# Where the decoder kernel copies the old key and value caches: gate and up phases or down phases of the feed-forward layer

## The chip, the cores and the metric

The kernel runs on one core of a Trainium2 chip. The metric is the device time of one execution in microseconds (us); of the kernel before there are three timed runs and one profiled execution. The engines named below are PE (matmul, and PEld for its weight loads), DVE (vector), ACT (scalar), POOL (general purpose; here it starts some of the DMAs) and SP (starts most of the DMAs). DMAs that SP starts run in queue q1, those that POOL starts in queue q0; both queues are worked off by the same 16 DMA engines.

## The reference, cut to what matters

One layer of a hybrid decoder is computed for a prompt of 2048 tokens and for 8 sample sequences of 4 new tokens each: attention with three dilated windows, a state-space mixer, an output projection, and a SwiGLU feed-forward layer. The feed-forward layer is

```python
ff = (jax.nn.silu(h2 @ w_gate) * (h2 @ w_up)) @ w_down
y = x1 + gate2 * ff
```

with D_MODEL = 1024 and FFN_HIDDEN = 2816, everything in 32-bit floats. Besides y, the function returns the updated window buffers of the samples: the old caches of 2048 positions without their first 4, and the 4 new keys or values behind them,

```python
k_all = jnp.concatenate([cache_k, k], axis=1)
return o, k_all[:, t:], v_all[:, t:]
```

So 8 key caches and 8 value caches of 4 MB each are copied, almost unchanged, from an input in DRAM to an output in DRAM. Nothing in the kernel reads those outputs.

## The kernel before, in words

The feed-forward layer is the last stage. It runs over FB = 4 blocks of 512 tokens (block 3 also has the 32 sample tokens). A block has two phases.

**Gate and up phase.** 11 pairs of hidden tiles (NPAIRS), each made by 7 products in the manner of Strassen (PRODUCTS), on matmuls of 256 columns (272 in block 3; line 2728). Each value is split into a high and a low part, and three matmuls make one product.

**Down phase.** Two halves h of 512 output columns, each over 11 pieces q of w_down (HALF_PIECES); a piece is 24 matmuls of 512 columns (line 2749), made in `down_product`. After the last matmul of piece q, for all q but the last of a half, PE increments the semaphore `w_used`; so it counts 20 in a block.

**Weights.** SP loads weights in raw pieces of 512 KB (two DMAs of 256 KB each) into a ring of RAWS = 8 places: `load_raw`, lines 2565 (gate and up, runs of 512 bytes) and 2570 (down, runs of 2 KB). A piece is loaded once the one 8 before it was used (`raw_freed`). For each product or piece ACT makes the high part (`fill_hi`, line 2841) and DVE the low part (`fill_lo`, line 2910) in a ring of SLOTS = 4 places; in the down phase a piece takes two of them, one for the weights and one for the activations, so a piece is filled after PE has finished the piece two before it. In block 3 PE also reads the raw pieces themselves, for the samples (`sample_parts`, line 2741): after piece 0 it does pieces 0 to 3, after piece 2 pieces 4 and 5, and so on; after piece 6 it does 8 and 9. A raw place is not free there until that was done.

**The next block's input.** In the down phase of blocks 0 to 2 SP also loads the next block's seven input parts (`load_x_part`, lines 2577 and 2580, 512 KB each in runs of 1 KB), in the order B11, B21, T1, T2, B22, T4, T3, right behind the first weight piece of half 1 (`main` of `sp_part`: `if i == BLOCK_RAWS - HALF_PIECES`). ACT and DVE split them between the fills of the down phase: with X_AT = 4, ACT's main loop does `fill_hi` twice for step i (which is piece i + 2) and, from i = 4 on, `x_hi(b + 1, i - 4)` (line 2848), which waits until the part has landed. An engine works off its instructions in the order written, so a wait in `x_hi` holds every later `fill_hi`. DVE does `x_lo` from i = 5 on, and `x_sum` 0 and 1 at i = 6, for which T1, T2 and B22 have to be there.

**The copies.** POOL issues them in `pool_part`: 16 calls of `move(i)`, four to a block, each one DMA of 4088 KB from cache to output (line 2646) and one of 8 KB with the new rows (line 2647). Nothing waits for them but POOL at the very end. Between them POOL loads the residual rows (`load_rows`, line 2655; once for each half) and stores the finished ones (line 2679). Before the change POOL waits ahead of each copy on the semaphore `product`, which DVE increments four times in a pair: the copies go out after the pairs 0, 3 (all four products of the first 1, 4, 6 and 9 pairs), 5 and 8 of the gate and up phase.

Of the kernel before, what the change touches and what calls it, by code (L numbers as in the profile page):

```python
# [2457 lines left out]
NPAIRS = HC // 2  # L2458
PRODUCTS = 7
HALF_PIECES = HC // 2  # L2460
# [9 lines left out]
def ffn_parts(nc, t, const, P, M, sig):  # L2470
# [12 lines left out]
    def is_last(b, h):  # L2483
        return b == FB - 1 and h == 1

    def tile_at(b, h, j):
        if is_last(b, h):
            j = LAST_ORDER.index(j)
        return TBASE[b] + h * len(TILES[b]) + j
# [13 lines left out]
    def product_end(g, p, j):  # L2503
        return 2 * PRODUCTS * g + 2 * p + j + 1
# [40 lines left out]
    def all_stored(eng, sem):  # L2545
        for p in range(2):
            eng.wait_ge(sem[p], 16 * ((TILES_C + 1 - p) // 2))
# [93 lines left out]
    def pool_part(pool):  # L2641
        moves = [(src, new, out, s) for src, new, out in (("cache_k", "k_new", "k_sample"), ("cache_v", "v_new", "v_sample")) for s in range(NB)]

        def move(i):
            src, new, out, s = moves[i]
            pool.dma_start(t[out][s, 0:PAST - TS, :], t[src][s, TS:PAST, :]).then_inc(d_m, 16)
            pool.dma_start(t[out][s, PAST - TS:PAST, :], t[new][s * TS:(s + 1) * TS, :]).then_inc(d_m, 16)

        def load_rows(b, h):
            cols = slice(h * 512, (h + 1) * 512)  # L2650
            before = 16 * (b * 2 + h + (1 if b == FB - 1 and h else 0))
            if before:
                pool.wait_ge(d_y, before)
            at = b * 512
            pool.dma_start(yp[:, :, :], t["x1"][at:at + 512, cols].rearrange("(j p) n -> p j n", p=128)).then_inc(d_x, 16)

        def load_sample_rows(h):
            pool.dma_start(ys[96:128, :], t["x1"][SEQ:ROWS, h * 512:(h + 1) * 512]).then_inc(d_x, 16)

        all_stored(pool, h2_stored)  # L2660
        all_stored(pool, x1_stored)
        for b in range(FB):
            load_rows(b, 0)
            for i in range(4):
                pool.wait_ge(product, 4 * (b * NPAIRS + (1, 4, 6, 9)[i]))
                move(4 * b + i)
            if b == FB - 1:
                pool.wait_ge(made, product_end(FB * NPAIRS - 1, PRODUCTS - 1, 1))
                load_sample_rows(0)
            for h in range(2):  # L2670
                if h:
                    load_rows(b, 1)
                    if b == FB - 1:
                        load_sample_rows(1)
                if is_last(b, h):
                    continue
                cols = slice(h * 512, (h + 1) * 512)
                pool.wait_ge(added, tile_at(b, h, len(TILES[b]) - 1) + 1)
                pool.dma_start(t["y_prompt"][b * 512:b * 512 + 512, cols].rearrange("(j p) n -> p j n", p=128), yp[:, :, :]).then_inc(d_y, 16)  # L2679
                if b == FB - 1:  # L2680
                    pool.dma_start(t["y_sample"][:, cols], ys[96:128, :]).then_inc(d_y, 16)
        pool.wait_ge(d_m, 16 * 4 * NB)
        pool.wait_ge(d_y, 16 * 2 * FB)
# [225 lines left out]
    def dve_part(dve):  # L2909
# [175 lines left out]
        return {"fill_lo": fill_lo, "x_lo": x_lo, "x_sum": x_sum, "weight_sum": weight_sum, "main": main}  # L3085

    return {"pool": pool_part, "sp": sp_part, "pe": pe_part, "act": act_part, "dve": dve_part}


# [171 lines left out]
```

## Time and profile before

| | |
|---|---|
| three timed runs | 2691.6, 2691.68, 2695.4 us, median 2691.68 |
| the profiled execution | 2692.48 us, its span 2690.7 us |
| busy in the span | PE 2618.1 us (97%), PEld 84%, DVE 70%, ACT 48%, POOL 14% |
| DMA | 473.93 MB, mean 176 GB/s; q1 353.78 MB (40.9% of the 16 engines), q0 116.29 MB (13.0%) |
| chain that ended last | PE 72%; its lines 2728 and 2749 (feed-forward) 31% and 18% of the span |

The span is what the profiler sees of one execution; 1.8 us lie around it. Times in the rows are counted from its start. The feed-forward layer begins at about 1280 us. A row of a timeline gives start, duration, engine, line, operation and, in brackets, the engine's idle time ahead of it with what ended that. "to landing" is the time from the issue of a DMA until its semaphore says that all of it is there.

### The profile page before, as it was taken

What the parts mean: (1) busy time and instruction counts of PE and PEld (TensorE: products, weight loads), DVE (VectorE), ACT (ScalarE), POOL (GpSimd) and SP (SyncE); (2) the same over time, 40 slices, a digit from 0 to 9 for tenths busy, and PEclk for the clock granted to TensorE, in tenths of its full rate; (3) what the DMA queues carried; (4) which work ended last, traced back from release to release, by engine and by line L of the source; (5) the groups of instructions that cost most, each with busy time, mean ns of one, the idle gap of its engine ahead of it and who ended that gap; (6) DMA issues with size and microseconds to landing.
All of it is one profiled execution on the core that took longest, in us unless ns stands there. A gap on an engine that the chain in (4) does not pass through costs nothing.

```text
span 2690.7 us, 46777 instructions
## 1 busy us (share of the span) xinstructions
PE 2618.1 (97%) x18021; PEld 2251.1 (84%) x18021; DVE 1887.0 (70%) x3500; ACT 1290.2 (48%) x2508; POOL 373.6 (14%) x535
## 2 busy tenths in 40 slices
PE   6999999999999999999899999999999999999998
PEld 3678888777787778778899989999899998999976
DVE  6647887557767558677888568885687867787644
ACT  4212221337889556665555444554445544455432
POOL 2107787430001000000000000000000000000000
PEclk8999999999999989999999999999999999999999
DMA  9663334853333896443855646656456564565521
GB/s 336 199 201 114 120 120 141 282 182 121 123 121 110 338 354 208 154 158 120 264 169 173 219 128 185 181 157 230 131 178 180 168 212 144 169 175 159 168 94 58
DMA packets 340183, 473.93 MB, mean 176 GB/s; under 512 B 31553, under 2 KB 252993, under 8 KB 331378
## 3 DMA queue, kind: packets, MB, share of 16 engines
q1 hardware_dynamic: 320968, 353.78, 40.9%
q0 software_dynamic: 16544, 116.29, 13.0%
q8 instruction: 144, 2.36, 0.4%
q10 hardware_dynamic: 2450, 0.87, 0.1%
q14 instruction: 77, 0.63, 0.1%
HBM read 390.09 MB, written 147.37 MB: 200 GB/s over the span
## 4 chain that ended last, share of the span: by engine, by line
PE 72%; ACT 3%; DVE 2%; issue 1%; DMA 0%; ACTq 0%; SPq 0%; DVEq 0%
PE f_ps L2728 31%; PE f_ps L2749 18%; PE c_ps_w L2165 7%; PE a_o_ps L406 2%; PE a_s_ps L377 2%; PE a_t_ps L388 2%; PE c_ps_glu L2140 2%; PE b_ps_t L1787 1%; ACT a_probs L444 1%; PE a_o_ps L414 1%; PE b_ps_s L1799 1%; PE b_ps_o L1824 1%; PE a_t_ps L357 1%; PE b_ps_p L1809 1%; PE c_ps_mT L2149 0%
## 5 line engine op out<-in xcount | busy, mean ns | idle before, releaser
L2728 PE MATMUL f_ps<-f_x,f_ws 128*128 128x256 f32 (+1 forms) x7392 | 894.8, 284 | 13.1 <-ACT f_us L2856 6.4
L2728 PEld LDWEIGHTS f_ps<-f_x,f_ws 128*128 128x128 f32 x7392 | 893.5, 189 | 14.4 <-issue 10.3
L2749 PE MATMUL f_ps<-f_ws,f_ws 128*128 128x512 f32 x2112 | 483.5, 390 | 0.0
L2749 PEld LDWEIGHTS f_ps<-f_ws,f_ws 128*128 128x128 f32 x2112 | 395.7, 188 | 91.9 <-issue 8.4
L946 PE MATMUL p_out_ps<-p_w,p_hT 128*128 128x512 f32 x1620 | 379.8, 392 | 1.1 <-DVE p_qk L1222 1.1
L946 PEld LDWEIGHTS p_out_ps<-p_w,p_hT 128*128 128x128 f32 x1620 | 300.9, 188 | 73.0 <-issue 11.6
L2910 DVE TENSOR_TENSOR f_ws<-f_raw,f_ws 128x1024 fp32r<-128x1024 f32 x176 | 215.1, 1222 | 189.6 <-ACT f_ws L2841 187.7
L2910 DVE TENSOR_TENSOR f_ws<-raw,f_ws 128x1024 fp32r<-128x1024 f32 x176 | 215.0, 1222 | 181.6 <-ACT f_ws L2841 179.6
L2841 ACT ACTIVATE f_ws<-f_raw 128x1024 fp32r<-128x1024 f32 x176 | 185.8, 1057 | 242.2 <-PE f_ps L2749 139.3
L2841 ACT ACTIVATE f_ws<-raw 128x1024 fp32r<-128x1024 f32 x176 | 185.8, 1057 | 236.2 <-PE f_ps L2749 134.3
L444 ACT ACTIVATE a_probs<-a_probs,a_o 128x256 f32<-128x256 f32 (+1 forms) x384 | 171.1, 451 | 1.6 <-DVE a_o L487 1.6
L2856 ACT ACTIVATE f_us<-f_ps 128x256 f32<-128x256 f32 (+1 forms) x264 | 101.2, 385 | 144.0 <-PE f_ps L2728 141.2
L487 DVE CUSTOM_DVE_ANT_0 a_probs<-a_s_ps,a_mask 128x256 f32<-128x256 f32 (+1 forms) x384 | 117.7, 364 | 60.7 <-issue 58.7
L2165 PE MATMUL c_ps_w<-c_wout_h,c_mT 128*128 128x512 f32 (+1 forms) x544 | 130.8, 397 | 1.8 <-ACT c_mT L2269 1.8
L2165 PEld LDWEIGHTS c_ps_w<-c_wout_h,c_mT 128*128 128x128 f32 (+1 forms) x544 | 98.6, 183 | 27.7 <-ACT c_mT L2269 2.3
L2910 DVE TENSOR_TENSOR f_ws<-f_a,f_ws 128x1024 fp32r<-128x1024 f32 x88 | 107.2, 1218 | 4.7 <-ACT f_ws L2841 4.7
L863 ACT ACTIVATE p_qk<-p_out_ps 128x1024 f32<-128x1024 f32 (+1 forms) x17 | 17.4, 1025 | 172.3 <-PE p_out_ps L946 172.3
L2841 ACT ACTIVATE f_ws<-f_a 128x1024 fp32r<-128x1024 f32 x88 | 92.0, 1045 | 7.3 <-PE f_ps L2728 7.3
L406 PE MATMUL a_o_ps<-a_probsT,a_v 128*64 128x128 f32 x1200 | 86.7, 281 | 0.2 <-DVE a_probsT L470 0.2
L2679 POOL DMA_DIRECT2D out_dram<-f_yp x7 | 5.4, 777 | 576.4 <-DVE f_yp L3006 479.1
L388 PE MATMUL a_t_ps<-ident,a_probs 128*128 128x128 f32 x600 | 83.9, 277 | 0.2 <-ACT a_probsT L437 0.2
L1216 DVE TENSOR_REDUCE p_hss<-p_qk 128x16 f32<-128x1024 f32 (+1 forms) x17 | 20.7, 1219 | 87.7 <-ACT p_qk L863 87.5
(375 smaller groups left out, 3702.7 us busy)
## 6 DMA issues: line engine op xcount, KB each, us to landing
out_dram<-in_cache_k_dram POOLq DMA_DIRECT2D x8, 4088.0 KB, 14.4
out_dram<-in_cache_v_dram POOLq DMA_DIRECT2D x8, 4088.0 KB, 14.4
raw<-in_w_gate_dram SPq DMA_DIRECT2D x88, 256.0 KB, 4.1
raw<-in_w_up_dram SPq DMA_DIRECT2D x88, 256.0 KB, 4.6
f_raw<-in_w_gate_dram SPq DMA_DIRECT2D x88, 256.0 KB, 4.1
f_raw<-in_w_up_dram SPq DMA_DIRECT2D x88, 256.0 KB, 4.6
f_raw<-in_w_down_dram SPq DMA_DIRECT2D x88, 256.0 KB, 3.1
raw<-in_w_down_dram SPq DMA_DIRECT2D x88, 256.0 KB, 3.2
```

The lines of the kernel that those rows point to most:

```text
L377: mm = pe.matmul(bank[:, at:at + blocks * QB], turned_q, keys(kW, half, pair, n, blocks), start=True, stop=True)
L388: mm = pe.transpose(bank[:, c * QB:(c + 1) * QB], pr[:, n % 2, hd, b * QB:(b + 1) * QB], ident[:, :])
L406: mm = pe.matmul(o_ps[n % 2][e * HD:(e + 1) * HD, pair * QB:(pair + 1) * QB], v[:, (n - (blocks - 1 - b)) % 4, hd * HD:(hd + 1) * HD], prT ...
L444: e = act.activation(pr[:, n % 2, hd, 0:w], pr[:, n % 2, hd, 0:w], ACT.Exp, scale=-1.0, bias=o[:, n % ORING, AW + hd:AW + hd + 1], accum_o ...
L487: mx = dve.tensor_tensor_reduce(pr[:, n % 2, hd, 0:w], s_ps[quad][hd % 2][:, at:at + w], mask[n // BLOCKS][:, 2 * QB - w:], -SCALE, 3e38, ...
L946: mm = pe.matmul(out, hT[:, n % 2, a, k, :], w[b][k][:, c * 512:(c + 1) * 512], start=(k == 0 and i == 0), stop=(k == KT - 1 and i == 2))
L2165: mm = pe.matmul(ps_w[0:r, cols], mT[:, a, k, 0:r], w_out(b, k)[:, cols], start=(i == 0 and k == 0), stop=(i == 2 and k == KT - 1))
L2728: mm = pe.matmul(ps[place % 8][:, 0:w], ws[s % SLOTS][:, y, j * 512 + k * 128:j * 512 + (k + 1) * 128], x_half(b, p, z)[:, k], start=(p < ...
L2749: mm = pe.matmul(ps[down_bank(b, h, j)][:, :], ws[(s + 1) % SLOTS][:, y, at + j * 128:at + (j + 1) * 128], ws[s % SLOTS][:, z, at:at + 512 ...
L2841: act.activation(slot_half(s, 0), src, ACT.Copy).then_inc(w_hi, 1)
L2856: act.activation(us[:, j, i, 0:w], ps[pair_bank(b, n, "A", j) % 8][:, 0:w], ACT.Copy).then_inc(copied, 1)
L2910: sub = lambda out, x, y: dve.tensor_tensor(out, x, y, ALU.subtract)
```

## The change

The semaphore and the value on which POOL waits ahead of each copy are others. The copies are the same, in the same order, four to a block.

```diff
         for b in range(FB):
             load_rows(b, 0)
             for i in range(4):
-                pool.wait_ge(product, 4 * (b * NPAIRS + (1, 4, 6, 9)[i]))
+                pool.wait_ge(w_used, 2 * b * (HALF_PIECES - 1) + (1, 3, 5, 7)[i])
                 move(4 * b + i)
             if b == FB - 1:
                 pool.wait_ge(made, product_end(FB * NPAIRS - 1, PRODUCTS - 1, 1))
```

After it, the four copies of a block wait until PE has finished the pieces 0, 2, 4 and 6 of half 0 of that block's down phase.

## Rows read from the trace of the kernel before

**Rows 1.** The page's costliest groups: PE in gate/up (L2728) and down (L2749).
```profile
L2728 PE MATMUL f_ps<-f_x,f_ws 128*128 128x256 f32 (+1 forms) x7392 | 894.8, 284 | 13.1 <-ACT f_us L2856 6.4
L2749 PE MATMUL f_ps<-f_ws,f_ws 128*128 128x512 f32 x2112 | 483.5, 390 | 0.0
```
**Rows 2.** Stretches: block 1's gate/up, then down phase; length, PE, PEld, DVE, ACT, POOL busy, PEclk, DMA share, GB/s.
```profile
1644.50:1852.00 207.50, 207.50 (x1753) 207.50 (x1754) 168.37 (x220) 110.63 (x178) 4.75 (x9) 1.00 0.67 203
1852.00:1971.50 119.50, 119.50 (x528) 98.92 (x528) 71.70 (x67) 50.24 (x51) 1.57 (x2) 1.00 0.44 141
```
**Rows 3.** Timeline of PE: feed-forward start, block 0 gate/up and down, block 1 gate/up.
```profile
1290.98 5.31 PE L2728 MATMUL f_ps<-f_x,f_ws 128*128 128x256 f32 x24 [4.66 <-issue]
...
1303.08 208.96 PE L2728 MATMUL f_ps<-f_x,f_ws 128*128 128x256 f32 x1752 [3.07 <-ACT f_us L2856]
1511.88 119.89 PE L2749 MATMUL f_ps<-f_ws,f_ws 128*128 128x512 f32 x528
...
1644.47 207.52 PE L2728 MATMUL f_ps<-f_x,f_ws 128*128 128x256 f32 x1752 [1.35 <-ACT f_us L2856]
```
**Rows 4.** Timeline of POOL: the second copy of block 1.
```profile
1716.37 0.50 POOL L2646 DMA_DIRECT2D out_dram<-in_cache_k_dram  x1 [58.03 <-DVE f_a L2987]
```
**Rows 5.** List of DMA issues, whole span: count, KB each, median us to landing.
```profile
out_dram<-in_cache_k_dram POOLq DMA_DIRECT2D x8, 4088.0 KB, 14.4
...
raw<-in_w_down_dram SPq DMA_DIRECT2D x88, 256.0 KB, 3.2
...
f_xf<-scratch_h2T SPq DMA_DIRECT2D x28, 512.0 KB, 6.4
```
**Rows 6.** DMA queues, 1378.5 to 1387 us, inside block 0's second copy: packets, MB, share.
```profile
q0 software_dynamic: 46, 3.01, 102.6%
q1 hardware_dynamic: 29, 0.01, 0.6%
```
**Rows 7.** Line 2570, loads issued 1476 to 1484 us, beside block 0's fourth copy.
```profile
L2570 SPq DMA_DIRECT2D f_raw<-in_w_down_dram x8: 327/432/446, 1477.8 to 1483.6; - x8
...
DMA to landing us min/median/max: 12.8/13.6/14.9
```
**Rows 8.** Timeline of SP in block 0's down phase: pieces 10 and 11, then the input parts.
```profile
1519.98 0.80 SPq L2570 DMA_DIRECT2D f_raw<-in_w_down_dram  x2
...
1525.35 0.80 SPq L2570 DMA_DIRECT2D f_raw<-in_w_down_dram  x2
1526.26 0.93 SPq L2577 DMA_DIRECT2D f_xf<-scratch_h2T  x2
```
**Rows 9.** Timeline of ACT in block 0's down phase: B11's split, then the fill of piece 7.
```profile
1541.24 1.04 ACT L2848 ACTIVATE f_x<-f_xf 128x1024 fp32r<-128x1024 f32 x1
1544.76 1.06 ACT L2841 ACTIVATE f_ws<-raw 128x1024 fp32r<-128x1024 f32 x1 [2.48 <-PE f_ps L2749]
1545.73 1.04 ACT L2841 ACTIVATE f_ws<-f_a 128x1024 fp32r<-128x1024 f32 x1
```
**Rows 10.** Timeline of DVE: the end of the same fill, and `x_sum` 0 and 1.
```profile
1547.00 1.22 DVE L2910 TENSOR_TENSOR f_ws<-f_a,f_ws 128x1024 fp32r<-128x1024 f32 x1
...
1553.58 2.54 DVE L2910 TENSOR_TENSOR f_xf<-f_xf 128x1024 f32<-128x1024 f32 x2
```
**Rows 11.** DMA queues, 1530 to 1541 us, when only the input parts were loaded.
```profile
q1 hardware_dynamic: 3642, 4.08, 105.8%
```
**Rows 12.** Stretches at the feed-forward start, columns as in rows 2.
```profile
1293.00:1296.00 3.00, 3.00 (x16) 3.00 (x15) 3.00 (x5) 0.00 (x0) 0.00 (x0) 0.50 0.99 275
1296.00:1299.00 3.00, 3.00 (x28) 3.00 (x27) 1.87 (x3) 2.87 (x3) 0.00 (x0) 1.00 1.16 294
```
**Rows 13.** Timeline of PE in block 3's down phase: the samples' parts after pieces 0 and 6.
```profile
2551.01 1.07 PE L2741 MATMUL f_ps<-raw,f_as 128*32 128x512 f32 x8
...
2588.22 1.06 PE L2741 MATMUL f_ps<-raw,f_as 128*32 128x512 f32 x8
```
**Rows 14.** Timeline of SP in block 3's down phase: piece 8 and half of piece 9.
```profile
2552.15 2.20 SPq L2570 DMA_DIRECT2D raw<-in_w_down_dram  x3
```

## The prediction

> **What bounds the kernel now.** I began with the page's costliest groups, to see which engine sets the feed-forward layer's time. PE stands idle ahead of all 7392 gate and up matmuls for 13.1 us in total, and for 0.0 us ahead of the 2112 down matmuls [rows 1]. The stretches say the same phase by phase: in block 1 PE is busy 207.50 of 207.50 us in gate and up and 119.50 of 119.50 us in down, at full clock [rows 2]. So the layer is bound by PE in both phases, and the copies, which now run in the gate and up phases, are hidden. The timeline of PE then gives the pace: a piece of the down phase takes 119.89 / 22 = 5.45 us [rows 3].
>
> The DMA columns look as if they spoke for the change: 203 GB/s and a share of 0.67 with the copies in, 141 GB/s and 0.44 in the down phase [rows 2]. But a mean over 120 us does not say which transfer is late. For that I read what a copy does to the loads beside it.
>
> **What a copy does to its neighbours.** A copy lands 14.4 us after its issue [rows 5]. Between 1378.5 and 1387 us, inside one copy, q0 moved 46 packets and q1 only 29, and those make 0.01 MB [rows 6]: a packet of a copy is 3.01 MB / 46 = 65 KB, one of a weight load 512 bytes. So a DMA engine takes at most one packet of q1 for one of q0, however large either is. 46 packets took 102.6% of 16 engines for 8.5 us, so 3.03 us each; the 4088 KB are 64 packets, 4 to an engine, and a copy holds the engines for 4 x 3.03 = 12.1 us, in which q1 gets at most some 4 packets on each. What that costs a load: down weights land in a median of 3.2 us [rows 5], but in 13.6 us when issued beside a copy [rows 7]. Today that hurts nobody, because weights are loaded 8 pieces ahead and copies lie far apart (POOL waits 58 us ahead of block 1's second [rows 4]).
>
> The Trainium skill (DMA: Bandwidth & Descriptors, section Queues, rings and completion order) says that an engine drains a whole packet of typically 9 to 17 descriptors from one ring before it goes to the next. By that rule loads would get some ten times as much beside a copy; by these rows, where each of q1's packets is a single run of 512 bytes, they don't. The rule returns below as a rival.
>
> **Part by part.** *Removed:* four copies from each gate and up phase. PE was busy there all the time, so this gives nothing, at most the idle time that could be theirs: 1.35 us at the start of block 1 [rows 3], the same assumed for blocks 2 and 3, and the 1.4 us by which block 0's gate and up phase is longer than block 1's (208.96 against 207.52); the 4.66 and 3.07 us of block 0's start [rows 3] come before its first copy. I take 0; the bound is a gain of 5.4 us.
>
> *The new waits:* POOL waits on PE's count in place of DVE's. Behind it on POOL stand the next copies, the residual loads and the stores; the residual rows of half 0 are asked for ahead of the copies, the store follows half 0, after the last copy was issued. Only the samples' first residual rows now queue behind block 3's copies; DVE needs them at the end of half 0, after those have landed. 0 us.
>
> *Added to blocks 0 to 2:* four copies, one every two pieces, that is every 10.9 us. One holds the engines for 12.1 us, so the four run without a gap. In block 0 the first is issued when piece 0 ends, at 1511.88 + 5.45 = 1517.3 us [rows 3]; the last lands at 1517.3 + 14.4 + 3 x 12.1 = 1568 us. In all that time q1 gets at most about 16 packets on each engine. The loads issued since then, in order, are piece 10 (1519.98), piece 11 (1525.35) and the input parts (from 1526.26) [rows 8]. A weight piece is 256 runs of 2 KB, 16 to an engine; a part 512 runs of 1 KB, 32 to an engine. So the 16 packets carry piece 10 and no more. Piece 11 and B11 (1.05 MB together) follow at the pace of 4.08 MB in 11 us [rows 11], in 2.8 us: B11 lands at 1571 us.
>
> Who waits for B11? ACT, which today splits it at 1541.24 us, before the fill of piece 7 [rows 9]. ACT now stands there until 1571. From the split to the end of the fill on DVE it takes 1.0 us and then the 3.5 us from 1544.76 to 1548.22 [rows 9, 10], so PE can begin piece 7 at 1575.5 us in place of 1511.88 + 7 x 5.45 = 1550.0. The stall is 25.5 us. It cannot hold back the copies in its turn, since piece 6 is filled before it, and its end releases the fourth.
>
> After an idle time of 4.66 us, 24 matmuls took 5.31 us [rows 3] at a granted clock of 0.50 (1.2 GHz), and the next ran at 1.00 [rows 12]; at the pace of block 1 (207.52 / 1752) they would have taken 2.8 us. So 2.5 us more for the restart: 28 us a block. Blocks 1 and 2 have the same order of work: 3 x 28 = 84 us. The later parts land about 1.4 us apart, quicker than ACT and DVE use them, and cost nothing more.
>
> *Added to block 3:* no input parts follow. But PE itself reads the raw pieces, 8 and 9 after piece 6, at 2588.2 us [rows 13]. They are asked for from 2552.15 us [rows 14], just behind the first copy, which is issued at 2551.0, when piece 0 ends. They are 32 packets on an engine; the copies leave them about 16 and what falls into the small gaps between copies (two pieces and their samples' parts take 12.1 to 13 us here). The fourth copy is issued at 2588.2 and lands 14.4 later, at 2602.6; piece 9's rest follows in 1.4 us. PE waits 16 us, and 2.5 for the clock: 18 us.
>
> *Sum:* 84 + 18 = 102 us on the profiled execution's own 2692.48, which is 0.8 above the median of the runs: **2795 us**. Bounds: if a copy starts only when the one before has landed, the four take 4 x 14.4 = 57.6 in place of 50.7 us, a stall of 32.4, and a clock loss of twice 2.5 makes 37 a block; with 27 in block 3, 139 us, 2831. If the clock costs nothing and piece 11 slips in too, 24 a block; if the gaps in block 3 let its pieces through, 3 us there: 75 us, 2767.
>
> **The rivals.** *Loads get some ten packets a turn (0.09).* B11 and what is ahead of it are 64 runs on an engine, 7 turns of 3.03 us: it lands in time. B22, the fifth part, ends at run 192, which is 19 turns, and so after the copies, at about 1570 us. DVE needs it for its sums, today at 1553.58 and 2.5 us long [rows 10], ahead of the 3.5 us of piece 9's fill: PE gets that at 1576, and it was due at 1560.9. That is 15 us a block; with twenty packets a turn B22 lands at 1549 and nothing waits. In block 3 the pieces come through. Between 0 and 45 us in all, at the middle about 2717 us. The rule quoted above from the Trainium skill would make it come out this way. Against it stand the 29 packets of rows 6.
>
> *No difference (0.05).* The loads find gaps enough, since a copy issued in a calmer phase takes under 10.9 us, or ACT's part is there in time: 2692 us. For it speaks the DMA share of 0.44 [rows 2]; against it the 14.4 us of the copies, whose packets filled the engines by themselves in rows 6.
>
> *Faster (0.02).* The copies cost PE something in the gate and up phases, through the late loads at a block's beginning, and nothing in the down phases. It decides only if the down phase has no late load; its price is at most the 5.4 us above: 2687 us.
>
> That the copies stay where they were is no case: each piece adds one to the count, 20 in a block, and the four values name pieces 0, 2, 4 and 6.
>
> **How the numbers follow.** The forecast has 0.84, with a range of its own of 2767 to 2831. The range of 2758 to 2832 takes in nearly all of that and a weaker stall, and leaves the rivals out. A difference of 0.2% (5.4 us) is about what a measurement of this kernel can tell from none. Slower by more: 0.84 + 0.09 = 0.93; within: 0.05; faster: 0.02.
>
> **What would show it.** In the profile after: the copies' issues 10.9 us apart in each down phase; the input parts' time to landing at 30 to 50 us in place of 6.4 [rows 5]; ACT's line 2848 waiting for the load of f_xf some 25 us in each of three blocks; PE's line 2749 idle for about 95 us, where it had 0.0; a granted clock of 0.5 after each stall; gate and up phases as long as before. The prediction is wrong if the input parts land within 15 us beside the copies, if the four copies take under 44 us together, or if PE stalls at another place than pieces 7 (blocks 0 to 2) and 8 (block 3).

## The result, and the profile after

The changed kernel takes 2805.07 us (median of 4 runs, 2800.45 to 2806.01), the kernel before 2692.24 us (4 runs): a ratio of 1.0413, 95% interval 1.0395 to 1.0431. The profiled execution took 2806.01 us, its span is 2804.2 us, 113.5 more than before.

The page's costliest groups, to set beside [rows 1]:

```profile
L2728 PE MATMUL f_ps<-f_x,f_ws 128*128 128x256 f32 (+1 forms) x7392 | 895.9, 284 | 13.2 <-ACT f_us L2856 6.7
...
L2749 PE MATMUL f_ps<-f_ws,f_ws 128*128 128x512 f32 x2112 | 491.6, 394 | 90.2 <-DVE f_ws L2910 90.2
```

Taking the copies out of the gate and up phases has given nothing: the idle time there is 13.2 us, against 13.1 before. In the down phase, ahead of line 2749, PE never waited; now it waits there for 90.2 us. The timeline of PE (start, duration, count, and in brackets the idle time ahead) says where:

```profile
1515.21 38.28 PE L2749 MATMUL f_ps<-f_ws,f_ws 128*128 128x512 f32 x168
1583.33 83.91 PE L2749 MATMUL f_ps<-f_ws,f_ws 128*128 128x512 f32 x360 [29.84 <-DVE f_ws L2910]
1667.08 11.52 PE L2728 MATMUL f_ps<-f_x,f_ws 128*128 128x256 f32 x96
...
1956.39 83.40 PE L2749 MATMUL f_ps<-f_ws,f_ws 128*128 128x512 f32 x360 [30.76 <-DVE f_ws L2910]
...
2327.77 83.73 PE L2749 MATMUL f_ps<-f_ws,f_ws 128*128 128x512 f32 x360 [29.59 <-DVE f_ws L2910]
...
2709.11 1.92 PE L2741 MATMUL f_ps<-f_raw,f_as 128*32 128x512 f32 x4 [8.90 <-DMA f_raw<-in_w_down_dram]
2712.24 1.92 PE L2741 MATMUL f_ps<-f_raw,f_as 128*32 128x512 f32 x4 [1.21 <-DMA f_raw<-in_w_down_dram]
```

168 matmuls are 7 pieces (0 to 6), so PE stalls ahead of piece 7, once in each of the blocks 0 to 2, for 30 us. Block 0's down phase takes 1667.08 - 1515.21 = 151.9 us in place of 119.7; blocks 1 and 2 are longer by 32.6 and 31.7, block 3 by 13.7. That is 110.2 of the 113.5 us. The rows that these lengths rest on beside those above are, in the kernel before, the first gate and up row behind block 0's down phase and the first row of block 3's, which runs to the end of the span, and then the first row of block 3's in the changed kernel:

```profile
1631.60 11.52 PE L2728 MATMUL f_ps<-f_x,f_ws 128*128 128x256 f32 x96
...
2545.47 5.61 PE L2749 MATMUL f_ps<-f_ws,f_ws 128*128 128x512 f32 x24
...
2645.28 5.61 PE L2749 MATMUL f_ps<-f_ws,f_ws 128*128 128x512 f32 x24
```

The other 3.3 lie ahead of the down phase of block 0, 2.1 of them ahead of its gate and up phase, where both kernels run the same instructions.

PE's releaser is DVE, but DVE is only the last of a chain. The chain that ended last, in order of time, names its beginning:

```profile
1529.89 48.96 DMA f_xf<-scratch_h2T
1578.86 0.02 issue
1578.88 0.02 ACT f_x L2848
...
1580.91 2.37 DVE f_ws L2910 x2
1583.29 0.04 issue
1583.33 83.92 PE f_ps L2749 x360
```

The timeline of ACT shows the wait itself, between the fill of piece 6 and the split of B11:

```profile
1543.62 1.04 ACT L2841 ACTIVATE f_ws<-f_a 128x1024 fp32r<-128x1024 f32 x1
1578.88 1.06 ACT L2848 ACTIVATE f_x<-f_xf 128x1024 fp32r<-128x1024 f32 x1 [34.22 <-DMA f_xf<-scratch_h2T]
1579.84 1.04 ACT L2841 ACTIVATE f_ws<-raw 128x1024 fp32r<-128x1024 f32 x1
```

In [rows 9] the split came at 1541.24 with nothing to wait for. Beside it stands what POOL issued, by its timeline, four copies 10.9 us apart:

```profile
1521.15 0.53 POOL L2646 DMA_DIRECT2D out_dram<-in_cache_k_dram  x1 [209.54 <-PE f_ps L2749]
...
1532.03 0.51 POOL L2646 DMA_DIRECT2D out_dram<-in_cache_k_dram  x1 [9.84 <-PE f_ps L2749]
...
1553.79 0.50 POOL L2646 DMA_DIRECT2D out_dram<-in_cache_k_dram  x1 [9.90 <-PE f_ps L2749]
```

and what the two DMA queues then moved (packets, MB, share of the 16 engines), first from 1523 to 1534 us, then from 1534 to 1538, then from 1561 to 1564:

```profile
q0 software_dynamic: 50, 3.27, 87.3%
q1 hardware_dynamic: 32, 0.07, 1.9%
...
q1 hardware_dynamic: 264, 0.49, 51.9%
q0 software_dynamic: 60, 0.79, 47.2%
...
q0 software_dynamic: 61, 1.05, 100.8%
q1 hardware_dynamic: 61, 0.09, 11.9%
```

The first pair is [rows 6] once more: 32 packets of q1 beside 50 of q0, and 2% of the bytes. The second pair is something the prediction did not have, a gap between the first copy and the second, in which q1 moved 0.49 MB in 4 us. The third shows packet for packet in the changed kernel itself. Of q0's 61 packets there, 16 have 65 KB and the others 512 or 4 bytes (the 8 KB DMAs of the new rows go out in packets of 512 bytes), and beside each of the small ones q1 had a turn too.

### The profile page after: what moved, and what is told of

The parts are those of the page before. It is cut to its first block, busy times and chain, and to the rows that moved or that the text cites. A ratio compares the mean times of both kernels' runs of the same rounds, so it can differ in the third digit from the quotient of the medians.

```text
span 2804.2 us, 46777 instructions
## 1 busy us (share of the span) xinstructions
PE 2628.7 (94%) x18021; PEld 2256.6 (80%) x18021; DVE 1886.9 (67%) x3500; ACT 1289.9 (46%) x2508; POOL 373.4 (13%) x535
## 4 chain that ended last, share of the span: by engine, by line
PE 67%; DMA 4%; ACT 3%; DVE 2%; another core or an unknown queue 2%; issue 1%; SPq 0%; ACTq 0%; DVEq 0%
PE f_ps L2728 30%; PE f_ps L2749 15%; PE c_ps_w L2165 6%; DMA f_xf<-scratch_h2T 4%; PE a_o_ps L406 2%; PE a_s_ps L377 2%; PE a_t_ps L388 2%; PE c_ps_glu L2140 2%; PE b_ps_t L1787 1%; ACT a_probs L444 1%; PE a_o_ps L414 1%; PE b_ps_s L1799 1%; PE b_ps_o L1824 1%; DVE f_ws L2910 1%
## 5 line engine op out<-in xcount | busy, mean ns | idle before, releaser
L2728 PE MATMUL f_ps<-f_x,f_ws 128*128 128x256 f32 (+1 forms) x7392 | 895.9, 284 | 13.2 <-ACT f_us L2856 6.7
L2728 PEld LDWEIGHTS f_ps<-f_x,f_ws 128*128 128x128 f32 x7392 | 894.5, 190 | 14.5 <-issue 10.4
L2749 PE MATMUL f_ps<-f_ws,f_ws 128*128 128x512 f32 x2112 | 491.6, 394 | 90.2 <-DVE f_ws L2910 90.2
L2749 PEld LDWEIGHTS f_ps<-f_ws,f_ws 128*128 128x128 f32 x2112 | 401.0, 191 | 185.6 <-DVE f_ws L2910 92.9
L2856 ACT ACTIVATE f_us<-f_ps 128x256 f32<-128x256 f32 (+1 forms) x264 | 101.0, 385 | 145.2 <-PE f_ps L2728 142.5
L2848 ACT ACTIVATE f_x<-f_xf 128x1024 fp32r<-128x1024 f32 (+1 forms) x28 | 29.7, 1062 | 126.2 <-DMA f_xf<-scratch_h2T 109.5
```

The lines of the kernel that those rows point to most:

```text
L2728: mm = pe.matmul(ps[place % 8][:, 0:w], ws[s % SLOTS][:, y, j * 512 + k * 128:j * 512 + (k + 1) * 128], x_half(b, p, z)[:, k], start=(p < ...
L2749: mm = pe.matmul(ps[down_bank(b, h, j)][:, :], ws[(s + 1) % SLOTS][:, y, at + j * 128:at + (j + 1) * 128], ws[s % SLOTS][:, z, at:at + 512 ...
L2856: act.activation(us[:, j, i, 0:w], ps[pair_bank(b, n, "A", j) % 8][:, 0:w], ACT.Copy).then_inc(copied, 1)
```

## The experiments

The theory: a DMA engine takes packets of its two queues in turn, so a queue with 65 KB packets keeps the one with 0.5 to 2 KB packets out; four copies without a pause hold back the next block's input parts, and ACT, waiting for the first of them, holds back PE's next weights. Its rivals: what counts is how many bytes are asked for in the down phase; or the copies cost something wherever they are. Each kernel was timed beside the kernel before on one chip; the last four are medians of two runs. The first cut is against the kernel before, the others are against the changed kernel. Where the copies are more or fewer DMAs, POOL's wait at the very end counts accordingly, which the cuts leave out.

**The copies left out** (from the kernel before):

```diff
-            pool.dma_start(t[out][s, 0:PAST - TS, :], t[src][s, TS:PAST, :]).then_inc(d_m, 16)
...
```

> This kernel is the kernel before with the sixteen 4088 KB copies left out (the 8 KB DMAs with the new rows stay, the old rows of the two outputs are not written). It measures the term of the sum that was set to 0: what the copies cost in the gate and up phases. My theory: PE hid them, so the time is that of the kernel before, 2692 us within 2 us, and PE's idle time at line 2728 stays at 13 us. Rival: the copies did cost something there through late weight loads; then it is up to 5.4 us (0.2%) faster, about 2687 us.

2692.28 us beside 2693.24, ratio 1.0 (0.9991 to 1.0009). Its page:

```profile
L2727 PE MATMUL f_ps<-f_x,f_ws 128*128 128x256 f32 (+1 forms) x7392 | 895.9, 284 | 13.0 <-ACT f_us L2855 6.6
```

The copies cost nothing in the gate and up phases: without any, the idle time is 13.0 us. So no place for them can beat the kernel before by more than the 0.1% of that interval.

**The copies spread over the down phase** (two of them behind the residual rows of half 1):

```diff
-                pool.wait_ge(w_used, 2 * b * (HALF_PIECES - 1) + (1, 3, 5, 7)[i])
-                move(4 * b + i)
+                if i < 2:
+                    pool.wait_ge(w_used, 2 * b * (HALF_PIECES - 1) + (6, 10)[i])
+                    move(4 * b + i)
...
+                    for i in (2, 3):
+                        pool.wait_ge(w_used, 2 * b * (HALF_PIECES - 1) + (14, 17)[i - 2])
+                        move(4 * b + i)
```

> The four copies of a block stay in the down phase, but go out after pieces 5 and 9 of half 0 and 3 and 6 of half 1, so behind the input parts and 16 to 22 us apart in place of 10.9. My theory (a burst of copies keeps the loads of q1 from landing): every load gets through between two copies, the input parts land in 6 to 9 us as in the kernel before, nothing waits, and the time is 2692 us within 4 us. Rival (the down phase as such is the wrong place, because its loads and the copies ask for too much of the DMA engines): most of the loss of 113 us stays, above 2760 us.

2693.95 us beside 2693.24, ratio 1.0005 (0.9996 to 1.0014). The input parts' loads (line 2577) there:

```profile
DMA to landing us min/median/max: 3.8/6.4/9.2
```

The median is that of [rows 5]. All sixteen copies lie in the down phases and nothing is lost. In blocks 0 to 2 the copies went out 16 to 27 us apart; in block 3 the last two were 7 us apart (2654.21 and 2661.26 us), after the last weight had landed. The rival of the bytes falls: the loss belongs to the burst and to its place ahead of the input parts. Which of the two counts for how much, the later burst below separates.

**Two copies in the down phase:**

```diff
-                pool.wait_ge(w_used, 2 * b * (HALF_PIECES - 1) + (1, 3, 5, 7)[i])
+                if i < 2:
+                    pool.wait_ge(product, 4 * (b * NPAIRS + (1, 6)[i]))
+                else:
+                    pool.wait_ge(w_used, 2 * b * (HALF_PIECES - 1) + (1, 3)[i - 2])
```

> Two copies of each block stay in the gate and up phase (after pairs 0 and 5), two go out in the down phase after pieces 0 and 2, as the first two of the changed kernel. My theory: B11 lands when the second copy has, some 29 to 33 us after piece 0, and ACT wanted it 24 us after it; PE's stall at piece 7 is 2 to 6 us a block in place of 30, block 3 has none; 2692 + 3 x 4 = 2704 us (2693 to 2712). Rival (the loss is in proportion to what is copied in the down phase): half of 113 us stays, about 2749 us.

2717.15 us beside 2693.24, ratio 1.0087 (1.0074 to 1.0101): 24 us, outside the range of either theory, but far from half of 113. PE's timeline:

```profile
1557.01 84.12 PE L2752 MATMUL f_ps<-f_ws,f_ws 128*128 128x512 f32 x360 [5.17 <-DVE f_ws L2913]
```

The stall is at piece 7, as expected, and of the size expected (5.2, 5.4 and 4.8 us in the three blocks). What the sum had left out is the restart: 360 matmuls took 84.12 us, 2.4 more than 15 x 5.45. 3 x (5.1 + 2.5) = 23.

**Only block 3 changed:**

```diff
-                pool.wait_ge(w_used, 2 * b * (HALF_PIECES - 1) + (1, 3, 5, 7)[i])
+                if b < FB - 1:
+                    pool.wait_ge(product, 4 * (b * NPAIRS + (1, 4, 6, 9)[i]))
+                else:
+                    pool.wait_ge(w_used, 2 * b * (HALF_PIECES - 1) + (1, 3, 5, 7)[i])
```

> Blocks 0 to 2 copy as in the kernel before, block 3 as in the changed kernel. My theory: block 3 has its own loss, by the raw pieces that PE itself reads for the samples, so this kernel keeps the 14 us that block 3's down phase was longer, with PE's stall at pieces 10 and 11: 2706 us (2702 to 2711). Rival (block 3's loss is a consequence of the three stalls ahead of it): 2692 us.

2703.79 us beside 2693.24, ratio 1.0042 (1.0029 to 1.0056). Block 3's down phase takes 2701.6 - 2543.15 = 158.5 us in place of 145.2, so 13.2 of the changed kernel's 13.7 us are there without the stalls of blocks 0 to 2. PE's timeline has the changed kernel's first wait at the same place and of the same length:

```profile
2606.98 1.92 PE L2744 MATMUL f_ps<-f_raw,f_as 128*32 128x512 f32 x4 [8.90 <-DMA f_raw<-in_w_down_dram]
```

Block 3 has a loss of its own, by the raw pieces.

**The same bytes in small packets:**

```diff
-            pool.dma_start(t[out][s, 0:PAST - TS, :], t[src][s, TS:PAST, :]).then_inc(d_m, 16)
+            for odd in range(2):
+                pool.dma_start(t[out][s, odd:2016:2, :], t[src][s, TS + odd:TS + 2016:2, :]).then_inc(d_m, 16)
+            pool.dma_start(t[out][s, 2016:PAST - TS, :], t[src][s, TS + 2016:PAST, :]).then_inc(d_m, 16)
...
```

> The changed kernel with the same bytes copied at the same points, but each copy cut into packets of one row (2 KB): two DMAs of every second row for the first 2016 rows and one for the last 28, in place of one DMA with packets of 65 KB. My theory (an engine takes a packet of each queue in turn, so a queue with large packets gets nearly all): with 2 KB packets the input parts get about a third of the bytes, land 4 to 5 us one after the other, B11 before 1541 us of a span like that of before; the stalls at piece 7 are gone or under 5 us each and the time is 2692 to 2710 us. Rival (what counts is the number of bytes that are asked for in the down phase): no gain, 2790 us or more.

2779.87 us beside 2692.46, ratio 1.0322 (1.0292 to 1.0351): a miss by 70 us. It lies between the two theories, 25 of the 113 us gained. The DMA queues from 1550 to 1560 us show why, and show the rule too:

```profile
q0 software_dynamic: 778, 2.87, 77.5%
q1 hardware_dynamic: 777, 0.77, 24.4%
```

778 packets beside 777: in turn, exactly. But most packets of q0 here hold two of the 2 KB rows (673 of the 778 have 4096 bytes, the mean is 2.87 MB / 778 = 3.7 KB), one of q1 a single run of 1 KB, so the parts got a fifth of the bytes and not a third. B11 is split at 1548.45 us in place of 1578.88; the parts behind it are late instead, and PE stalls in smaller pieces, 20.4 us in block 0. Block 3 lost only 0.9 us (146.1 against 145.2); its raw pieces have runs of 2 KB, twice those of the parts, which would fit, but this was not tested by itself.

**The same bytes in packets of 2560 bytes,** as four DMAs of every fourth run:

```diff
+            to, old = (x.rearrange("(m r) c -> m (r c)", r=5).rearrange("m (h n) -> m h n", h=4)
+                       for x in (t[out][s, 0:2000, :], t[src][s, TS:TS + 2000, :]))
+            for h in range(4):
+                pool.dma_start(to[:, h, :], old[:, h, :]).then_inc(d_m, 16)
...
```

> The kernel with small copies had packets of two rows (4 KB: 2.83 MB in 740 packets of q0 beside 736 packets of q1 with 0.74 MB), so the input parts got a fifth of the bytes, 74 GB/s, 7 us a part. Here the first 2000 rows of each copy are cut into runs of 2560 bytes, four DMAs of every fourth run, so that two of them don't make a packet of 4 KB; the last 44 rows are one DMA. Same bytes, same points. My theory (packet for packet, in turn): q0 and q1 again move as many packets each while both have work; the parts get 1.0 of 3.6 KB, about 105 GB/s, 5 us a part; the seventh lands some 10 us earlier in its block, and the three blocks win about 10 us each: 2780 - 30 = about 2750 us (2735 to 2765). Rival (bytes count, not packets; or the number of DMAs): 2780 us or more.

2760.6 us beside 2695.33, ratio 1.0249 (1.0214 to 1.0283). The time lies in the range, but not for the reason given. From 1540 to 1550 us:

```profile
q0 software_dynamic: 680, 2.94, 79.2%
q1 hardware_dynamic: 678, 0.66, 20.0%
```

Packet for packet again; but most of q0's packets again held two runs (536 of the 680 have 5120 bytes) and grew to 4.3 KB on average, so the parts got less, not more. Why this kernel is faster than the one with packets of two rows was not tested. What the runs show is the turn: 61 to 61, 778 to 777 and 680 to 678 where both queues had work, and never more of q1 than of q0 beside the large packets (29 to 46, 32 to 50).

**The split of the input parts eight pieces later:**

```diff
-    X_AT = 4
+    X_AT = 12
```

> The changed kernel with X_AT = 12 in place of 4: ACT and DVE split the input parts in half 1 of the down phase, eight pieces (43.5 us) later. My theory (PE stalled because ACT stood at the split of B11 ahead of the fill of piece 7): ACT's wait for the load of f_xf is gone. What is late next is piece 12, whose load stands behind the input parts in q1: it lands at about 73 us of the down phase, and PE wants it at 65; so stalls of 8 to 16 us a block at piece 12, block 3 as before: 2692 + 3 x 12 + 14 = about 2742 us (2725 to 2760). Rival (the stall comes from the weights' loads or the copies alone, not from ACT's place in its program): about 2805 us.

2750.74 us beside 2692.46, ratio 1.0213 (1.0181 to 1.0246). PE's timeline, block 0:

```profile
1513.33 60.05 PE L2749 MATMUL f_ps<-f_ws,f_ws 128*128 128x512 f32 x264
1579.93 7.62 PE L2749 MATMUL f_ps<-f_ws,f_ws 128*128 128x512 f32 x24 [6.55 <-DVE f_ws L2910]
1591.08 56.16 PE L2749 MATMUL f_ps<-f_ws,f_ws 128*128 128x512 f32 x240 [3.54 <-DVE f_ws L2910]
```

The stall at piece 7 is gone (264 matmuls are 11 pieces), and so is ACT's wait for f_xf. ACT now waits for the weights of pieces 11 and 12, which stand ahead of and behind the parts in q1. PE stalls for 10.1 us in all, at a granted clock of 0.50 after each (its next 24 matmuls took 7.62 us in place of 5.45). The time lies in the expected range, with the stall at two pieces and not at piece 12 alone. So it was ACT's place in its program that made the 30 us.

**The burst later:**

```diff
-                pool.wait_ge(w_used, 2 * b * (HALF_PIECES - 1) + (1, 3, 5, 7)[i])
+                pool.wait_ge(w_used, 2 * b * (HALF_PIECES - 1) + (6, 8, 10, 12)[i])
```

> The changed kernel with the four copies, again two pieces apart, after pieces 5, 7, 9 of half 0 and 1 of half 1, that is behind the landing of the input parts. My theory: no wait for f_xf is left (under 10 us in all); but a burst of four copies still keeps the weights out for some 55 us, and they are loaded 43 us ahead: PE stalls at a weight piece of half 1 (15 or so) for 5 to 15 us a block, 2692 + 4 x 10 = about 2730 us (2710 to 2755). Rival (any four copies in a row cost the same, wherever they lie): 2805 us.

2729.75 us beside 2692.46, ratio 1.0135 (1.0106 to 1.0165). PE's timeline, blocks 0 and 3:

```profile
1607.79 29.12 PE L2749 MATMUL f_ps<-f_ws,f_ws 128*128 128x512 f32 x120 [2.80 <-DVE f_ws L2910]
...
2662.98 12.93 PE L2749 MATMUL f_ps<-f_ws,f_ws 128*128 128x512 f32 x48 [20.56 <-DVE f_ws L2910]
```

ACT no longer waits for the input parts. PE stalls at piece 17 (16 in block 1) for 2.8 to 3.8 us, for a weight piece, as the theory has it. These three down phases are 4.7, 6.6 and 3.4 us longer than before, 14.7 together in place of the changed kernel's 96: behind the parts, the same burst costs about a seventh of what it costs ahead of them.

Block 3 is 20.9 us longer (166.1 against 145.2), and not by its weights. Its list of waits and the chain that ended last (in order of time) name another load:

```profile
DVE f_yp L3006 <- DMA f_ys<-scratch_x: 26.2, 1, 26.2
...
2640.88 0.50 POOL out_dram L2646
2641.38 0.47 POOL out_dram L2647
2641.85 16.29 DMA f_ys<-scratch_x
```

`f_ys` holds the samples' residual rows. POOL asks for them behind its four copies, and here the fourth goes out only at 2640.88 us, after half 0 has ended. The rows land at 2658.1 us; DVE needs them at the end of half 0, waits 26.2 us, and fills the weights of PE's next piece behind that. So the expected sum of 40 us was met (37) by two amounts that were not expected: less in blocks 0 to 2, and in block 3 a wait in POOL's program that is no matter of the two queues' packets.

## Why the prediction was right, and where it was off

**What bounds and what is removed.** Right. PE hid the copies, and the run without them shows the 0. The other 0 held as well: POOL asks for the samples' first residual rows behind block 3's copies, and no engine waited for them in the changed kernel. How near that was, the later burst shows, where the same order cost PE 20.6 us.

**Blocks 0 to 2: the mechanism and the place.** Right: ACT at the split of B11, PE ahead of piece 7, no second stall. The later split and the later burst each took that stall away, as the mechanism demands.

**Blocks 0 to 2: the size.** 30 us of stall in place of 25.5. The steps that were too small are "the four run without a gap" and "q1 gets at most about 16 packets on each engine". The fourth copy of block 0 landed 22.2 us after its issue, so from the first issue to the last landing the four took 1553.79 + 22.2 - 1521.15 = 54.8 us in place of 50.7. From 1521.15 to 1576 us the queues moved

```profile
q0 software_dynamic: 430, 16.77, 87.9%
q1 hardware_dynamic: 842, 1.32, 9.3%
```

The packets of q0 alone took 87.9% of these 54.85 us, 48.2, which is what was reckoned for four copies (4 x 12.1). Those of q1 took 5.1 us more: 53 packets on each engine, not 16. They went in the gap, since the second copy, issued at 1532.03, left the engines to q1 for part of the 4 us from 1534, and in the turns beside q0's small packets. The terms after it fit: B11 was there 2.9 us after that landing (2.8 predicted), from ACT's split to PE's start it was 1583.33 - 1578.88 = 4.5 us (1.0 + 3.5). That the 2.8 fits is in part luck: they were reckoned for piece 11 and B11 together, and by that landing 508 of the 512 packets of pieces 10 and 11 had begun. Their pace, too, is not that of the input parts alone: two weight pieces were loaded in the stretch of [rows 11]. ACT's wait, 34.2, 35.1 and 33.9 us, was announced as some 25; by the prediction's own times, 1541.24 to 1571, it would have been 30.

**The clock.** 2.5 us a restart predicted; 83.91 us for 15 pieces that take 81.8 at full clock are 2.2 (1.7 and 2.0 in blocks 1 and 2). The stretch behind the stall (length, busy times, granted clock 0.50, DMA share, GB/s):

```profile
1583.30:1587.00 3.70, 3.67 (x9) 2.90 (x10) 3.70 (x4) 1.37 (x2) 0.00 (x0) 0.50 1.08 377
```

**Block 3.** Right that PE waits for raw pieces, wrong at which: at 10 and 11, not at 8 and 9, and 13.7 us in place of 18. By the prediction's own last sentence this part of it was wrong. It is the same step: a gap between the first two copies. From 2666 to 2669 us q1 moved

```profile
q1 hardware_dynamic: 488, 0.89, 89.2%
```

and let piece 8 and half of piece 9 in; the other half landed at 2681.6 us, before PE wanted it at 2688. Pieces 10 and 11, asked for right behind them, had halves that landed only 53.9 and 51.0 us after their issue. PE came to wait 12 us later than reckoned, and the fourth copy landed 5 us later than reckoned (19.4 us after its issue, not 14.4), which leaves the smaller wait. The errors cancel in part: 96.4 + 13.7 = 110 us measured, 84 + 18 = 102 predicted, so 12 too few in blocks 0 to 2 and 4 too many in block 3; the other 3.3 us are those ahead of block 0's down phase.

**The rivals.** That loads get several packets a turn is excluded by the counts of packets above. That the loads find gaps enough was half true, for block 3's pieces 8 and 9. That the copies cost something before is excluded by the run without them, to within 0.1%.

**A sign that failed.** The input parts' time to landing did not rise to 30 to 50 us for all. Line 2577 after:

```profile
DMA to landing us min/median/max: 3.8/8.5/52.0
```

Only the first three parts of a block waited in the queue (up to 52.0 us). Then SP stood in its own program with the third issue, 50 us for the seven of block 0:

```profile
1529.89 50.48 SPq L2577 DMA_DIRECT2D f_xf<-scratch_h2T  x7
```

So those behind waited unissued, and in block 0 they then landed in 8 or 9 us. Taken by its words, the sign "within 15 us" was there for four of the seven; they were late all the same. A median to landing hides a wait that lies ahead of the issue; the chain and ACT's idle time show it.

## What to carry to other kernels

A phase with a low DMA share is not free room for a transfer: ask how large the packets of both queues are, how long the large one holds the engines, and which load with a near deadline is issued in that time. Smaller packets alone did not save the burst (25 of 113 us). Copies that nobody waits for did no harm here one at a time, 16 us and more apart, and most harm in a burst ahead of a load that is used soon; behind that load the same burst cost a seventh. If an engine waits for such a load in the middle of its program, the price is paid by whatever it was to do next. And look at what stands behind the copies in the issuing engine's own program: a later copy makes that later too.

## What the hardware showed that was not expected

A second copy issued while the first was running did not follow without a pause: between the two, q1 moved 0.49 MB in 4 us in block 0 and 0.89 MB in 3 us in block 3. Why is open. And copies made of short runs went out in packets of two runs: most had 4096 bytes for runs of 2 KB and 5120 for runs of 2560 bytes, while q1's packets of data in these stretches were single runs of 1 KB. SP could stand in one issue of an input part for 42.8 us; what it waits for there, the trace does not name.
